# A hybrid decoder layer on eight cores: the sample token's running sums of the MLP move from SBUF into PSUM banks

**Profiler page.** One profiled execution on the slowest core, in us unless ns is written; L12 is line 12 of the kernel. 1 busy time (PEld: TensorE's weight loads), 2 busy tenths in 40 slices (PEclk: granted clock), 3 DMA queues, 4 the chain that ended last, 5 costly groups with the idle time before them and its releaser, 6 DMA issues.

```text
span 661.4 us, 7797 instructions; the slowest of 8 cores (644.4 to 661.4 us)
## 1 busy us (share of the span) xinstructions
PE 526.3 (80%) x3000; PEld 451.4 (68%) x3000; DVE 409.5 (62%) x593; ACT 238.3 (36%) x337; POOL 242.6 (37%) x145
## 2 busy tenths in 40 slices
PE   0139986998998999999996995999769657865864
PEld 0039986987998989898986994985446434643554
DVE  0698585556467243535011372237799999999996
ACT  1654426666345633132213211124243224223421
POOL 2135211113200261111107725472075468456751
PEclk9998996999999999999999796599698789777967
DMA  5801100222458541001406535656056546754620
GB/s 133 224 32 33 64 11 22 63 64 65 113 167 263 160 128 33 33 1 67 93 1 208 161 97 160 192 206 254 21 187 211 169 161 203 213 185 150 203 96 32
DMA packets 59294, 80.67 MB, mean 122 GB/s; under 512 B 15964, under 2 KB 43760, under 8 KB 59256
## 3 DMA queue, kind: packets, MB, share of 16 engines
q1 hardware_dynamic: 50904, 72.54, 35.4%
q0 software_dynamic: 1536, 4.21, 2.0%
q10 hardware_dynamic: 6816, 3.41, 1.7%
HBM read 71.19 MB, written 8.96 MB: 121 GB/s over the span
## 4 chain that ended last, share of the span: by engine, by line
DVE 41%; PE 37%; issue 7%; ACT 6%; DMA 6%; another core or an unknown queue 2%; SPq 0%; DVEq 0%; ACTq 0%
DVE acc_u L1371 14%; DVE acc_d L1371 7%; PE PS L1609 6%; PE PS L1610 6%; PE PS L1614 6%; DVE acc L1096 4%; DMA x_all<-xT 3%; DVE x_all L1030 2%; DMA bv_d<-nat 2%; DVE acc_o L1316 2%; DVE acc_u L1369 1%; PE PS L1508 1%; PE PS L1668 1%; PE PS L1692 1%
## 5 line engine op out<-in xcount | busy, mean ns | idle before, releaser
L405 POOL TENSOR_TENSOR lo_c<-raw_c,hi_c 128x1024 fp32r<-128x1024 f32 x41 | 110.3, 2712 | 93.0 <-ACT hi_c L950 93.0
L1609 PE MATMUL PS<-act_hi,hi_a 128*128 128x342 f32 x384 | 127.1, 335 | 0.9 <-ACT hi_a L731 0.9
L1610 PE MATMUL PS<-act_lo,hi_a 128*128 128x342 f32 x384 | 123.1, 325 | 0.0
L416 POOL TENSOR_TENSOR lo_a<-raw_a,hi_a 128x1024 fp32r<-128x1024 f32 x16 | 41.5, 2594 | 213.8 <-ACT hi_a L731 213.8
L1371 DVE SCALAR_TENSOR_TENSOR acc_u<-raw_c,a2s,acc_u 128x512 f32<-128x512 f32 x56 | 96.1, 1717 | 2.8
L1609 PEld LDWEIGHTS PS<-act_hi,hi_a 128*128 128x128 f32 x384 | 74.2, 193 | 2.1 <-issue 2.0
L1610 PEld LDWEIGHTS PS<-act_lo,hi_a 128*128 128x128 f32 x384 | 74.4, 194 | 1.0 <-issue 1.0
L950 ACT ACTIVATE hi_c<-raw_c 128x1024 fp32r<-128x1024 f32 x41 | 42.3, 1053 | 79.3 <-DMA raw_c<-wup 52.3
L1614 PE MATMUL PS<-act_hi,lo_a 128*128 128x342 f32 x384 | 68.5, 321 | 0.0
L1815 PE MATMUL PS<-hi_c,uT_lo 128*128 128x512 f32 x64 | 27.3, 517 | 48.5 <-DVE uT_lo L1436 48.5
L1614 PEld LDWEIGHTS PS<-act_hi,lo_a 128*128 128x128 f32 x384 | 62.3, 190 | 0.0
(11 more groups left out here) (334 smaller groups left out, 1034.7 us busy)
## 6 DMA issues: line engine op xcount, KB each, us to landing
raw_c<-wup SPq DMA_DIRECT2D x32, 512.0 KB, 4.2
raw_c<-wdn SPq DMA_DIRECT2D x32, 512.0 KB, 4.4
raw_a<-win SPq DMA_DIRECT2D x23, 512.0 KB, 4.8
x_all<-xT SPq DMA_DIRECT2D x3, 1368.0 KB, 21.4
wo_t<-wo SPq DMA_DIRECT2D x8, 512.0 KB, 10.4
spare_a<-win SPq DMA_DIRECT2D x6, 512.0 KB, 7.4
kn_d<-nat SPq DMA_DIRECT2D x4, 512.0 KB
kn_g<-kn_d SPq DMA_DIRECT2D x8, 256.0 KB, 5.0
```

The costliest lines, as they stand in the source:

```text
L405: eng.tensor_tensor(lo_c[i][:, :], raw_c[:, j % N_RAW, :], hi_c[i][:, :].bitcast(F32), ALU.subtract).then_inc(m_lo[mode], 1)
L416: eng.tensor_tensor(lo, raw, hi.bitcast(F32), ALU.subtract).then_inc(w_lo_done, 1)
L1609: pe.matmul(out, hi[:, k, 0:m], act_hi[:, k, cs], start=(k == 0), stop=False)
L1610: pe.matmul(out, hi[:, k, 0:m], act_lo[:, k, cs], start=False, stop=False)
```

**Old kernel.**

| What | Value |
|---|---|
| Median of the timed runs | 655.14 us |
| All three timed runs | 655.06, 655.14 and 659.48 us |
| Span of the profiled execution on its slowest core (2) | 661.4 us |
| Median span of the cores 0 to 3, and of the cores 4 to 7, in that execution | 651.6 and 649.7 us |
| Busy share over the span: TensorE, VectorE, ScalarE, GpSimd | 80%, 62%, 36%, 37% |
| Data moved by the DMA engines | 80.67 MB, 122 GB/s over the span |
| Sums of the MLP (first start to last end, core 2) | 474.33 to 652.83 us |

**Reference program.**

```python
h = x + mix @ w_o
u = jax.nn.relu(rmsnorm(h, ln2) @ w_up)
return h + (u * u) @ w_down
```

**Modification.** Three things change, and all are in the MLP.

- The sample token's running sums are in PSUM: the up sums in bank 1 (`SU_B`), the down sums in banks 4 and 5 (`SD_B`), read and written there by VectorE. Only the last product of a sum writes into SBUF (`acc_u` or `acc_d`), where TensorE's column sums read it as before.
- A down tile is one instruction of 128 x 1024 columns across both banks, where it was two of 512. `STEPS` counts the instructions up to each tile, and the waits on `samp_step` use it. Every product now waits for the one before it.
- To free the banks, the prompt tokens' up products of every chunk go to bank 0 alone, the down products to banks 2 and 3 as before, and the transposes of every chunk to bank 6 alone. So TensorE waits for the relu of the chunk before (from the second chunk on) ahead of an up tile, and for `uT_lo` of the chunk before ahead of the transposes.

Splitting into high and low parts, the order of the stream, the loads and their ring stay as they were.

```diff
+STEPS = [sum(1 + (t[0] == "up") for t in STREAM[:_j + 1]) for _j in range(len(STREAM))]
+UP_B, SU_B, DN_B, SD_B, UT_B, SUM_B = 0, 1, 2, 4, 6, 7
...
-                    sp.wait_ge(samp_step, 2 * o + 2)
+                    sp.wait_ge(samp_step, STEPS[o])
...
-                    act.activation(u_f[:, 0:HALF], PS[:, c % 2, :], ACT.Relu, scale=st2[:, 3:4]).then_inc(relu_done, 1)
+                    act.activation(u_f[:, 0:HALF], PS[:, UP_B, :], ACT.Relu, scale=st2[:, 3:4]).then_inc(relu_done, 1)
...
-            def sample(dst, w, col_s, fresh, lag):
-
-                if counted[0] > lag:
-                    dve.wait_ge(samp_step, counted[0] - lag)
-                if fresh:
+            def sample(dst, w, col_s, sums):
+
+                if counted[0]:
+                    dve.wait_ge(samp_step, counted[0])
+                if sums is None:
                     dve.tensor_scalar(dst, w, col_s, None, ALU.mult).then_inc(samp_step, 1)
                 else:
-                    dve.scalar_tensor_tensor(dst, w, col_s, dst, ALU.mult, ALU.add).then_inc(samp_step, 1)
+                    dve.scalar_tensor_tensor(dst, w, col_s, sums, ALU.mult, ALU.add).then_inc(samp_step, 1)
...
-                    if i == 0 and c >= 2:
-                        dve.wait_ge(u_sums, c - 1)
+
                     for f in range(2):
-                        sample(acc_u[:, c % 2, :], w[:, f * HALF:(f + 1) * HALF], a2s[:, 2 * i + f:2 * i + f + 1], i == f == 0, 0)
+                        k = 2 * i + f
+                        if k == 2 * PER - 1 and c >= 2:
+                            dve.wait_ge(u_sums, c - 1)
+                        sample(acc_u[:, c % 2, :] if k == 2 * PER - 1 else PS[:, SU_B, :], w[:, f * HALF:(f + 1) * HALF], a2s[:, k:k + 1],
+                               PS[:, SU_B, :] if k else None)
                 else:
-                    for f in range(2):
-                        sample(acc_d[:, f, :], w[:, f * HALF:(f + 1) * HALF], us[:, PER * c + i:PER * c + i + 1], (c, i) == (0, 0), 1)
+                    sums = both_flat(SD_B)
+                    sample(acc_d.rearrange("p f n -> p (f n)") if (c, i) == (NCH - 1, PER - 1) else sums, w, us[:, PER * c + i:PER * c + i + 1],
+                           sums if (c, i) > (0, 0) else None)
...
-                    dve.tensor_tensor(uT_lo[:, ss], PS[:, 5 + side % 2, :], uT_hi[:, ss].bitcast(F32), ALU.subtract).then_inc(uT_lo_ready, 1)
+                    dve.tensor_tensor(uT_lo[:, ss], PS[:, UT_B, :], uT_hi[:, ss].bitcast(F32), ALU.subtract).then_inc(uT_lo_ready, 1)
...
-                if c >= 2:
-                    pe.wait_ge(uT_lo_ready, c - 1)
+                if c:
+                    pe.wait_ge(uT_lo_ready, c)
                 for i in range(PER):
-                    last = pe.transpose(PS[:, 5 + c % 2, i * P:(i + 1) * P], u_n[:, c % 2, i * P:(i + 1) * P], ident[:, :])
+                    last = pe.transpose(PS[:, UT_B, i * P:(i + 1) * P], u_n[:, c % 2, i * P:(i + 1) * P], ident[:, :])
...
-                    if c >= 2:
-                        pe.wait_ge(relu_done, c - 1)
+                    if c:
+                        pe.wait_ge(relu_done, c)
...
-                        out = PS[:, c % 2 if up else 2 + f, :]
+                        out = PS[:, UP_B if up else DN_B + f, :]
...
-            pe.wait_ge(samp_step, 2 * len(STREAM))
+            pe.wait_ge(samp_step, STEPS[-1])
```

More of the change, by code:

```diff
@@ L1005, in _ @@
                         act.wait_ge(mlp_done, POS["dn", side - 2, PER - 1] + 1)
-                    act.activation(uT_hi[:, HALF * (side % 2):HALF * (side % 2 + 1)], PS[:, 5 + side % 2, :], ACT.Copy).then_inc(uT_hi_ready, 1)
+                    act.activation(uT_hi[:, HALF * (side % 2):HALF * (side % 2 + 1)], PS[:, UT_B, :], ACT.Copy).then_inc(uT_hi_ready, 1)
             for f in range(2):
@@ L1784, in side @@
             def side(c):
-                pe.wait_ge(samp_step, 2 * POS["up", c, PER - 1] + 2)
+                pe.wait_ge(samp_step, STEPS[POS["up", c, PER - 1]])
                 if c == 0:
```

**After the run.** Change in run time: -9.4%.

The changed kernel takes 596.47 us (median of 5 runs, 594.13 to 604.79) where the kernel before, run beside it, takes 655.14. The ratio is 0.9065, 95% interval 0.9017 to 0.9114. That is 58.7 us less; the forecast was 592, from 63.5 us less. The profiled execution took 594.98 us and has a span of 593.0 us on its slowest core (5).

What follows compares the result with a forecast made beforehand. VectorE's sums, held by GpSimd's subtractions, were taken to bound the kernel. Eight periods of 13.9 us plus 3.8 for the start give 115 in place of 178.5, 63.5 off the median 655.14: forecast 592 us, range 583 to 612.

Steps and rivals of the forecast that it cites:

- What bounds the kernel, and that the hits end: VectorE's MLP sums with two SBUF inputs wait for GpSimd's subtraction; a PSUM input ends this, 9.8 us a period.
- the five hits: In each period of VectorE's stream, five instructions held by GpSimd's subtractions, about 1.95 us each, 9.8 us together.
- Rival (2): Sums in the MLP still wait for GpSimd, 22.7 us a period, 652 to 658 us, no change; chance 0.05.
- What a sum costs in PSUM: Writing VectorE's sums to PSUM adds 0: 0.80 us for 512 columns in order, 1.36 for 1024.
- Rival (3): Sums reading and writing one PSUM bank take turns, 22.4 us a period or 24.8 with starts doubled, 675 us; chance 0.03.
- The width: Down sums of 1024 columns instead of two of 512 gain 0: 5.4 us a period either way.
- A period of VectorE: Four down and four up tiles of the MLP stream take VectorE 13.9 us, 8.5 less than before.
- the hit on the square of `us`: The VectorE step still with two SBUF inputs is held in 85% of cases, costing 1.0 us a period.
- What is late next: In the MLP's period VectorE needs 13.9 us, TensorE 13.4, GpSimd 12.0; TensorE's new waits cost little, 1 us ahead of chunk 1.
- TensorE by itself ... ends earlier: Over the MLP's whole stream TensorE needs 107 us by itself, so it ends before VectorE's sums.
- The sum: VectorE's sums take 8 periods of 13.9 us plus 3.8 for the start, 115 us, 63.5 less.
- The tail: The stretch after VectorE's last sums stays as it was, 8.6 us.

Runs made afterwards that it cites:

- no_read: Kernel before the change, with GpSimd's subtraction for the MLP's low parts replaced by a fill with zeros, low parts left out of the products: 581.27 us.
- out_psum: Changed kernel with each sum's second input from a constant SBUF tile, output left in PSUM, running sum left out: 656.75 us.
- sbuf_wide: Changed kernel with its sums put back into SBUF, down sums still 1024 columns wide: 654.42 and 655.18 us, 667.16 and 675.18 in disturbed runs.
- square_psum: Changed kernel with the square of `us` taking one input from PSUM: 594.43 us, run again 599.77 us.
- tail_v: Changed kernel with the square's input from PSUM, plus the last chunk's second down tile's low part made by VectorE instead of GpSimd: 597.17 us.

**Why the prediction came out as it did.**

- **What bounds the kernel, and that the hits end.** Right. 750 ns for sums in SBUF once GpSimd reads nothing, and 656.75 against 592.59 us for output against input, show the mechanism and that it is the second input's place. Only the plain first product, counted among the five hits, is held for another reason (`no_read`). Rival (2), that nothing changes, is what `out_psum` looks like.
- **What a sum costs in PSUM.** Taken as no more than in SBUF: 753 ns against 750 (`no_read`), the wide one 1288 against 1285 (the median in `sbuf_wide`). The Trainium skill, "VectorE: DVE Perf Modes", section "The TRN2 errata — SBUF-src ops pay a fixed extra latency per instruction", gives a fixed part of 120 cycles with a PSUM source and 58 with an SBUF source, at 0.96 GHz an estimate of 65 ns more. These rows don't bear it out either; the 3 ns leave no room for it. Rival (3), reading and writing by turns, is refuted by them.
- **The width.** Taken as worth 0. Without PSUM it is 654.42 and 655.18 in the undisturbed runs against 658.07, 3 us less and within the spread of the runs; with it, 596.54 against 596.47.
- **A period of VectorE.** Without the hit it is 8 sums from 491.38 to 498.25 less `uT_lo`, 6.27 us (6.4 predicted), and down sums of 5.57 (5.4). The term that was too small in the middle of this core's stream is the hit on the square of `us`. I had put it at 1.0 us. The line in the changed kernel says (min/median/max in ns):

```profile
L1417 DVE TENSOR_TENSOR us<-us x8: 161/1234/2420, 484.9 to 577.2; 128x4 f32<-128x4 f32 x8
```

The mean of 1359 ns is 1.2 us above the free 0.16. In the five periods from 491.38 to 563.88 the square takes 1.40, 2.36, 1.07, 2.42 and 1.61, 1.6 us too much in the mean, and these periods last 14.5 us in the mean against the predicted 13.9. I had let it wait for half a subtraction in 85% of cases. Over all 64 squares of the eight cores the mean is 1.28, 1.1 above the free 0.16, so for the kernel as a whole the 1.0 was about right, and core 5's middle periods were hit harder than most. The other cores lose 2.0 to 4.3 us in all to waits of VectorE for `uT_hi`, which the prediction allowed only at the start.
- **What is late next.** TensorE's period was predicted as 13.4 and is 13.44 where it doesn't wait, 13.9 to 15.1 where it does. Its wait for the relu ahead of chunk 1, put at 1 us, is 0.78. The step that failed is "TensorE by itself ... ends earlier". I compared whole sums, 107 and 115 us, and didn't look at the last stretch by itself. The stream ends with 8 split tiles in a row, and there GpSimd, which costs TensorE only 0.3 to 0.7 us a period in the middle, sets its pace: 18.8 us for eight, while TensorE needs 11.4 and a `side`. On core 5 VectorE ends 2.3 us before TensorE. On the other seven the two end within 0.05 us of each other, so there the failed step cost nothing yet. In `square_psum` it shows on all eight, 1.1 to 2.6 us. The start of GpSimd's last run has its own condition: the chain that ended last on core 5 leaves VectorE at 561.02 for the load of a down tile (5.30 us) and goes on over ScalarE's high parts.
- **The sum.** From the first sum to the start of `h_n` core 5 needs 118.6 us (116.3 and the wait of 2.3), the others 115.9 to 118.8, median of the eight 117.4, where 115.0 was predicted. Before it was 178.5 to 179.8, median 179.1. So this stretch lost 61.7 us, 1.8 less than forecast. The tail, taken as unchanged, gave 1.7 back: from `h_n` to VectorE's last instruction it is 6.06 us before and 4.3 to 5.0 now, as VectorE waits 0.7 to 1.2 in place of 2.5 us for the column sums of `acc_d`. That the two errors cancel, and that 178.5 on core 2 less 118.6 on core 5 gives 59.9, near the 58.7 measured, is luck. The time fell by 58.7 us in the first comparison and by 63.7 in the second (658.77 to 595.08), so the 4.8 us between forecast and result is no more than two comparisons of the same two kernels differ by, and no term accounts for it. Two prices of rivals leave out the 3.8 us for the start: with it rival (2) is 662 and rival (3), with the starts doubled, 679 us.
- **The clock.** The fall to 0.50 ahead of the down tiles is gone, as predicted: 1.00 over the period shown. With the square changed the cores granted 0.90 or 0.91 need 117.1 to 118.1 us for the sums, those with 1.00 110.9 to 112.8, and the slower ones then make the time.

**What to carry to other kernels.**

When a VectorE instruction has a mean far above its own minimum, lay GpSimd's timeline beside it before changing its size: here one operand from PSUM took all of the sums' excess away, and size, order and the output's place did next to nothing. Look at every two-SBUF-input instruction of the loop, however small, since hits can move to those that are left: large ones cost 27 us here, the small one nothing that could be measured in the kernel's time. And after such a gain look at the last stretch by itself, since another engine may set the pace only there.

**What was not expected of the hardware.**

- A 4-column VectorE instruction with two SBUF inputs took up to 2.42 us beside GpSimd's subtraction, where it takes 0.16 alone; 512 columns took up to 2.85 (`out_psum`). So the wait isn't set by its size.
- Such an instruction can wait for two GpSimd subtractions in a row (5.35 us in `tail_v`), when GpSimd has the next one ready.
- A plain product with one input and its output in SBUF is held even by a GpSimd instruction that only writes (1.18 us in place of 0.49 in `no_read`), while the sums with two SBUF inputs are not.
- GpSimd also pays: its subtraction takes 2.71 us in the mean with the hits and 2.39 without.
- Within one execution some cores were granted 0.91 of TensorE's clock over 100 us and others 1.00, with TensorE 98% to 99% busy on both. The 0.91 is a mean of stretches at 0.81 and at 1.00. With TensorE as the bound those cores need 6 us more than the 111 of the others.
